# A decoder step with its loops written out, a two-pass gate projection, and the first pair's small work moved into a projection

## The diff under test

The three loops (two in the FFNs, one over pairs) become Python loops, on every engine that has them, so that each step and pair has its own instructions with constants in the waits. The gate's high weights (16 columns) and low weights (from column 32) stand beside each other in one weight tile, with 48 columns. One matmul with XH and one with XL then take the place of three; the low weights meet XL as well. VectorE reads the two groups of rows and adds them. The decay products move from behind the values' job to its seventh step (of eight); the first pair's operands (`decode_queries`, `queries_lo`, `keys_lo`) and the decay's copy move ahead of the values' eviction `v_in`.

```diff
+GLO = 32
...
+        def gate_rows(lo):
+            w = WH[:, J_FG % 2, 0:KT * (GLO + NH)].rearrange("p (k m) -> p k m", m=GLO + NH)
+            return w[:, :, lo:lo + NH]
...
+            if first == J_FG:
+                nc.scalar.activation(gate_rows(0), gate_raw(), ACT.Copy).then_inc(w_hi, 1)
+                return
...
-            with sp.Fori(1, FSTEPS - 1) as step:
+            for step in range(1, FSTEPS - 1):
                 ffn(0, step)
...
-            job(pe, J_FG, 0, 0, XH, XL, before_k=stream_ready(2), m=NH)
+            pe.wait_ge(w_ready, J_FG + 1)
+            pe.wait_ge(acc_read, J_FG - 1)
+            for k in range(KT):
+                stream_ready(2)(k)
+                w = WH[:, J_FG % 2, k * (GLO + NH):(k + 1) * (GLO + NH)]
+                for y, part in ((XH, 0), (XL, 1)):
+                    for ch in range(3):
+                        mm = nc.tensor.matmul(psum[0:GLO + NH, ch, 0:CH], w, y[:, k, ch * CH:(ch + 1) * CH],
+                                              start=(k == 0 and part == 0), stop=(k == KT - 1 and part == 1),
+                                              skip_group_check=True)
+            mm.then_inc(job_done, 1)
...
-            job(pe, J_QKV + 2, 0, 0, XH, XL)
-
-            pe.wait_ge(acc_read, J_QKV + 3)
-            pe.wait_ge(b_const, 16 * B_CONSTS)
-            pe.wait_ge(lnx, 1)
-            (three matmuls into S_ps)
+            def decay_rows(k):
+                if k != KT - 2:
+                    return
+                pe.wait_ge(acc_read, J_QKV + 2)
+                pe.wait_ge(b_const, 16 * B_CONSTS)
+                pe.wait_ge(lnx, 1)
+                (the same three matmuls)
+            job(pe, J_QKV + 2, 0, 0, XH, XL, before_k=decay_rows)
...
-            nc.vector.tensor_tensor(thirds(zf), psum[0:NH, 0:3, 0:CH], thirds(RS[0:NH, :]),
+            nc.vector.tensor_tensor(thirds(zf), psum[0:NH, 0:3, 0:CH], thirds(RS[0:NH, :]), ALU.mult)
+            nc.vector.tensor_tensor(thirds(lf), psum[GLO:GLO + NH, 0:3, 0:CH], thirds(RS[GLO:GLO + NH, :]),
                                     ALU.mult).then_inc(acc_read, 1)
             dve.wait_ge(acc_read, J_FG + 1)
             dve.wait_ge(b_const, 16 * B_CONSTS)
-            nc.vector.tensor_scalar(zf, zf, bfg[:, 0:1], None, ALU.add).then_inc(fg_step, 1)
+            nc.vector.scalar_tensor_tensor(zf, zf, bfg[:, 0:1], lf, ALU.add, ALU.add).then_inc(fg_step, 1)
...
-            dve.wait_ge(lf_out, 16)
-            v_in(0, 0)
-            dve.wait_ge(df_mm, 1)
-            nc.vector.tensor_copy(DFc[:, :], S_ps[:, 0:DK]).then_inc(df_rd, 1)
-            dve.wait_ge(qx_zero, 2)
-            dve.wait_ge(f_out, 32 * FSTEPS)
...
-                if c == 0:
-                    decode_queries(0, 0)
-                    queries_lo(0, 0, 0)
-                    keys_lo(0, 0, 0)
-                else:
-                    v_in(c, t)
+                v_in(c, t)
+                if c > 0:
                     add_halves(c - 1, t, NQB - 1)
...
-            over_pairs(dve, pair)
+            dve.wait_ge(qx_zero, 2)
+            dve.wait_ge(f_out, 32 * FSTEPS)
+            decode_queries(0, 0)
+            queries_lo(0, 0, 0)
+            keys_lo(0, 0, 0)
+            dve.wait_ge(df_mm, 1)
+            nc.vector.tensor_copy(DFc[:, :], S_ps[:, 0:DK]).then_inc(df_rd, 1)
+            dve.wait_ge(lf_out, 16)
+            over_pairs(pair)
...
-def over_pairs(eng, pair):
-
-    pair(0, 0)
-    with eng.Fori(0, (NHP - 4) // 2) as t:
-        pair(1, t)
-        pair(2, t)
-    for c in range(NHP - 3, NHP):
+def over_pairs(pair):
+
+    for c in range(NHP):
         pair(c, 0)
```

More of the change, by code:

```diff
@@ L354, in load_weights, with gate_raw @@
             sp.dma_start(WR[:, par, 0:n], src).then_inc(raw_ld[par], 16)
+        def gate_raw():
+            return WR[:, J_FG % 2, 0:KT * NH].rearrange("p (k m) -> p k m", m=NH)
+        def gate_rows(lo):
+            w = WH[:, J_FG % 2, 0:KT * (GLO + NH)].rearrange("p (k m) -> p k m", m=GLO + NH)
+            return w[:, :, lo:lo + NH]
         def hi_weights(act, first, per=0, step=0):
@@ L375, in lo_weights @@
             dve.wait_ge(w_hi, J + 1)
+            if first == J_FG:
+                nc.vector.tensor_tensor(gate_rows(GLO), gate_raw(), gate_rows(0).bitcast(F32),
+                                        ALU.subtract).then_inc(w_ready, 1)
+                return
             nc.vector.tensor_tensor(WL[:, par, 0:n], WR[:, par, 0:n], WH[:, par, 0:n].bitcast(F32),
@@ L625, in pair @@
                     keys_twice(c + 1, t, 0)
-            over_pairs(sp, pair)
+            over_pairs(pair)
             sp.wait_ge(t_done, UNITS * NHP - 2)
@@ L703, in pair @@
                         gain(J_QKV + 3 * c + r, 6, t)
-            over_pairs(pool, pair)
+            over_pairs(pair)
             sum_squares(pool, 3)
@@ L866, in ffn_layer @@
                 ffn(L, 0, False)
-                with act.Fori(1, FSTEPS - 1) as step:
+                for step in range(1, FSTEPS - 1):
                     ffn(L, step, False)
@@ L969, in o_split_hi @@
                 nc.scalar.activation(YO[:, d, 0, :], X[:, d, :], ACT.Copy).then_inc(o_hi, 1)
-            over_pairs(act, pair)
+            over_pairs(pair)
             act.wait_ge(pv_done, PVS * NHP)
@@ L1091, in ffn_layer @@
                 ffn(L, 0, head=True)
-                with pe.Fori(1, FSTEPS - 1) as step:
+                for step in range(1, FSTEPS - 1):
                     ffn(L, step)
@@ L1104, in _ @@
             nc.tensor.transpose(psum[0:NS, 7, 0:NH], VS[0:NH, SEQ:T], ident[0:NH, 0:NH]).then_inc(lnt, 1)
-            job(pe, J_QKV + 2, 0, 0, XH, XL)
-            pe.wait_ge(acc_read, J_QKV + 3)
-            pe.wait_ge(b_const, 16 * B_CONSTS)
-            pe.wait_ge(lnx, 1)
[L1110 to L1115, removed]
+            def decay_rows(k):
+                if k != KT - 2:
+                    return
+                pe.wait_ge(acc_read, J_QKV + 2)
+                pe.wait_ge(b_const, 16 * B_CONSTS)
+                pe.wait_ge(lnx, 1)
+                nc.tensor.matmul(S_ps[:, 0:DK], LP[:, 0, :, :].rearrange("p b h -> p (b h)"), C0[:, :],
+                                 start=True, stop=False, skip_group_check=True)
+                nc.tensor.matmul(S_ps[:, 0:DK], LP[:, 1, :, :].rearrange("p b h -> p (b h)"), C1[:, :],
+                                 start=False, stop=False, skip_group_check=True)
+                nc.tensor.matmul(S_ps[:, 0:DK], LNX[:, :, :].rearrange("p b h -> p (b h)"), CN[:, :],
+                                 start=False, stop=True, skip_group_check=True).then_inc(df_mm, 1)
+            job(pe, J_QKV + 2, 0, 0, XH, XL, before_k=decay_rows)
             def pair(c, t):
@@ L1291, in o_k_step @@
                 return k_step(k, J_O % 2, J_O % 2, YOH, YOL, KT)
-            over_pairs(pe, pair)
+            over_pairs(pair)
             for k in range(1, KT):
@@ L1580, in ffn_layer @@
                 ffn(L, 0, False)
-                with dve.Fori(1, FSTEPS - 1) as step:
+                for step in range(1, FSTEPS - 1):
                     ffn(L, step, False)
```

## The computation

```python
def shared_kv(x, p):
    h = rmsnorm(x, p["norm_kv_g"])
    proj = jnp.einsum("btd,de->bte", h, p["w_kv"])           # 1024 x (1024 + 1024 + 16)
    k, v = proj[..., :hd], proj[..., hd:2 * hd]
    logf = log_sigmoid(proj[..., 2 * hd:] + p["b_forget"])   # one gate for each of 16 heads

# attention: logit[t,s] = q_t.k_s/sqrt(64) + F[t] - F[s], s <= t, F = cumsum(logf), softmax, times v
# the 8 sequences also see 256 cached keys, with cached logf

def conv_ffn(x, p, l, prev):                                  # twice, d_ff = 3072
    proj = jnp.einsum("btd,de->bte", rmsnorm(x, p["norm_f_g"][l]), p["w_f_in"][l])
    gate, up = proj[..., :D_FF], proj[..., D_FF:]
    gate, conv_new = causal_dwconv(gate, prev, w, b)
    return x + jnp.einsum("btf,fd->btd", gelu(gate) * up, p["w_f_out"][l])
```

## Baseline

| | |
|---|---|
| time, median of 3 | 2786.46 us (2786.32 to 2790.73) |
| time of the profiled execution | 2786.68 us |
| its span | 2784.9 us |
| TensorE matmul busy | 2722.1 us, 98% |
| VectorE, ScalarE, GpSimd busy | 50%, 30%, 4% |
| chain that ended last | TensorE 86%, VectorE 7%, ScalarE 3%, issue 3% |

### Profiler output for the unedited kernel

One profiled execution on the slowest core, in us unless ns is written; L12 is line 12 of the kernel. 1 busy time (PEld: TensorE's weight loads), 2 busy tenths in 40 slices (PEclk: granted clock), 3 DMA queues, 4 the chain that ended last, 5 costly groups with the idle time before them and its releaser, 6 DMA issues.

```text
span 2784.9 us, 40986 instructions
## 1 busy us (share of the span) xinstructions
PE 2722.1 (98%) x16951; PEld 2655.4 (95%) x16951; DVE 1396.5 (50%) x1947; ACT 840.0 (30%) x1270; POOL 120.2 (4%) x82
## 2 busy tenths in 40 slices
PE   8999999999999999999999999889999999999998
PEld 8999999999999999988888999789999999999998
DVE  6876354244245245357666666655542442442444
ACT  6765311111111012334444444443211110111121
POOL 1000100000000000310000000001000000000000
PEclk9999999999999999999999999899999999999999
DMA  3113111111111111132223233111111111111112
GB/s 135 40 39 105 44 46 45 49 46 45 49 46 39 54 46 39 54 100 89 86 79 96 87 98 100 54 46 39 54 37 56 46 37 57 41 42 56 40 44 80
DMA packets 91331, 166.32 MB, mean 60 GB/s; under 512 B 18066, under 2 KB 55154, under 8 KB 91026
## 3 DMA queue, kind: packets, MB, share of 16 engines
q1 hardware_dynamic: 91154, 163.72, 19.2%
HBM read 141.60 MB, written 13.70 MB: 56 GB/s over the span
## 4 chain that ended last, share of the span: by engine, by line
PE 86%; DVE 7%; ACT 3%; issue 3%; DMA 0%; DVEq 0%; SPq 0%; ACTq 0%
PE psum L385 73%; PE psum L1142 3%; PE psum L1249 2%; DVE SB L1709 2%; DVE PTL L1727 1%; PE psum L1230 1%; PE psum L1216 1%; PE psum L1189 1%; PE psum L1171 1%; ACT PTH L951 1%; DVE SB L1719 1%; ACT SB L928 1%; DVE QHL L1659 0%; DVE X L1686 0%; DVE X L1836 0%
## 5 line engine op out<-in xcount | busy, mean ns | idle before, releaser
L367 ACT ACTIVATE WH<-WR 128x1024 fp32r<-128x1024 f32 (+2 forms) x217 | 215.3, 992 | 1034.7 <-PE psum L385 1021.1
L385 PE MATMUL psum<-XH,WH 128*128 128x352 f32 x2400 | 519.5, 324 | 1.9 <-issue 1.9
L385 PE MATMUL psum<-XH,WL 128*128 128x352 f32 x2400 | 517.2, 323 | 0.0
L385 PE MATMUL psum<-XL,WH 128*128 128x352 f32 x2400 | 516.7, 323 | 0.0
L385 PEld LDWEIGHTS psum<-XH,WL 128*128 128x128 f32 x2400 | 410.3, 187 | 1.6
L385 PEld LDWEIGHTS psum<-XH,WH 128*128 128x128 f32 x2400 | 406.8, 188 | 4.1 <-issue 2.5
L385 PEld LDWEIGHTS psum<-XL,WH 128*128 128x128 f32 x2400 | 405.7, 187 | 1.6
L1568 DVE TENSOR_TENSOR X<-psum,X 128x1056 f32<-128x1056 f32 x63 | 79.2, 1258 | 371.2 <-PE psum L385 371.2
L376 DVE TENSOR_TENSOR WL<-WR,WH 128x1024 fp32r<-128x1024 f32 (+2 forms) x217 | 245.9, 1133 | 9.5 <-ACT WH L367 9.5
L385 PE MATMUL psum<-FYH,WH 128*128 128x352 f32 x1134 | 245.3, 324 | 0.0
L385 PE MATMUL psum<-FYH,WL 128*128 128x352 f32 x1134 | 244.4, 323 | 0.0
(11 more groups left out here) (255 smaller groups left out, 3822.0 us busy)
## 6 DMA issues: line engine op xcount, KB each, us to landing
WR<-in_wfi SPq DMA_DIRECT2D x96, 512.0 KB, 3.5
WR<-in_wfo SPq DMA_DIRECT2D x64, 384.0 KB, 3.0
WR<-in_wa SPq DMA_DIRECT2D x24, 512.0 KB, 3.6
WR<-in_wqkv SPq DMA_DIRECT2D x24, 512.0 KB, 4.0
X<-in_xT SPq DMA_DIRECT2D x16, 528.0 KB, 6.0
CC<-in_ck SPq DMA_DIRECT2D x128, 64.0 KB, 1.9
CC<-in_cv SPq DMA_DIRECT2D x128, 64.0 KB, 1.9
out_k<-KS SPq DMA_DIRECT2D x8, 528.0 KB, 2.7
```

What stands on the lines that cost most here:

```text
L367: nc.scalar.activation(WH[:, par, 0:n], WR[:, par, 0:n], ACT.Copy).then_inc(w_hi, 1)
L385: mm = nc.tensor.matmul(psum[0:m, 3 * slot + c, 0:CH], w, x[:, k, c * CH:(c + 1) * CH], start=(k == 0 and part == 0), stop=(k == nk - 1 an ...
```

## Forecast, written ahead of the run

TensorE was taken to bound the kernel, its matmuls busy for 98% of the span. Terms 3.95 + 1.3 + 3.1 = 8.4 us, plus half a microsecond, gave 2786.5 - 8.9 = 2777.5 us, range 2772 to 2783 us.

## On the chip

The kernel needs nearly the same time, 0.49% less.

The changed kernel takes 2776.39 us (median of 5 runs, 2770.61 to 2777.72). The kernel before took 2787.41 us in the same comparison (5 runs, 2786.32 to 2790.73). The ratio is 0.9951, with a 95% interval from 0.9940 to 0.9963: faster by about half a per cent. The prediction was 2777.5 us.

The account below looks back on a forecast made before the run.

Parts of the forecast that it names:

- The gaps where the loops go back: Two FFN loops and the pair loop: TensorE's idle 1.17, 0.76 and 2.02 us at each return go, 3.95 us.
- Waits inside the looped pairs: Inside the looped pairs: constants may shorten some waits, for which half a microsecond was added.
- The first pair's small work: Ahead of the first pair: waits of 1.78 and 1.10 us go, decay products remain; 3.1 us counted with short pauses.
- The gate job: Gate: 48 matmuls for 72 save 3.8 us; TensorE then waits some 2.5 us for values' low weights, leaving 1.3 us.
- The other side: Four once looped pairs: straight code changes TensorE's rhythm with VectorE, each takes 80.3 us; costs 9.7 us, about 2788 us.

## Review

### Why the prediction was right in sum and wrong in one step

The main cause of the measured gain is that the loops are written out. This alone took the kernel before from 2787.46 to 2778.45 us, and the whole change from 2787.41 to 2776.39 us. Of the rest, the moved small work (the decay products and the first pair's operands, now done during the values' projection) gives some 3 us, and leaving out the gate's third pass gives nothing or costs a little.

- **The gaps where the loops go back (forecast 3.95 us): right.** All three issue gaps (1.17, 0.76 and 2.02 us) are gone in the changed kernel. They come back (0.85, 1.09 and 2.03 us) where the loops are put back into the changed kernel. At all nine ways back in the three traced kernels with loops, a 16 KB packet of the DMA queue for instructions starts 2.6 to 3.0 us before the first matmul of the next turn; at the same places of the five kernels without loops there is none. So the gap goes with a fetch of instructions; that it is the fetch that TensorE waits for is argued from this timing. The Trainium skill, "Runtime: NRT & Kernel Launch", section "Instruction fetch mechanics", says that a taken branch to instructions that aren't held must fetch them by DMA before execution goes on. The trace agrees, with those packets and gaps of 0.76 to 2.22 us behind them.
- **Waits inside the looped pairs (forecast half a microsecond): right in kind, too small.** In the four looped pairs TensorE waited 6.2 us for the low parts of the probabilities, and 4.3 us at the same 12 places with the loops written out, where each wait for a semaphore has a constant in place of a value worked out from the loop's counter. TensorE's matmul there started 0.13 us after its operand was ready in the loop and 0.05 us after it written out (0.9 us over the 12 places), and ScalarE, one step ahead in the same chain, also started some 0.08 us later in the loop. That the value from the counter is what delays them is the likely reading; written-out code with such values wasn't run. With the 2.0 us gap this is most of the 4.16 us by which those pairs fell (311.48 to 307.32 us). With 1.38 and 1.04 us in the FFNs the loops make 6.6 us in the traces, where the forecast had 4.45.
- **The first pair's small work (forecast 3.1 us): right.** With the three-pass gate and the loops written out in both, the way from the values' projection to the first decode logits took 16.36 us with the small work behind the projection and 13.69 us with it inside; in the kernel before it was 16.71 us, so 2.7 to 3.0 us. The three small products stayed, the two waits (1.78 and 1.10 us) went.
- **The gate job (forecast 1.3 us left of 3.8): wrong.** The forecast saw that TensorE would reach the values' projection before its low weights were ready, because the chain on VectorE starts only when the cached log forget values have landed. It put the wait at 2.5 us; it was 3.24 us, mainly because those values came 23.57 us after the job's start instead of 23.09 us and the addition behind them took 1.35 us, not 1.25 us. It missed what follows: TensorE's granted clock fell to 0.5 during that idle time, at about 1205.7 us, and stayed there until about 1212.5 us, so that the first 5.5 us of the projection ran at half clock. This cost 2.4 us: the projection and small work took 16.13 us, and 13.69 us at full clock. The stretch from the gate to the first decode logits took 52.72 us with two passes and 50.88 us with three, in kernels that are otherwise the same. The two-pass gate alone, in the kernel before, left the time where it was (2788.38 against 2788.94 us, ratio 0.9994 to 1.0014, which alone would not exclude the forecast 1.3 us), and its trace shows 54.58 us for this stretch against 53.90. With the wait filled by 18 matmuls that compute nothing, the clock stayed at 1.0 and the stretch fell to 50.64 us. With the values' weights prepared ahead of the chain, the 3.9 us of the shorter job were all there at the start of the projection, and 2.06 us were lost to the next wait; the kernel took 2774.20 us. The Trainium skill, "TensorE: Matmul & The Clock Gate", section "Part 1: The HAM clock gate (the "warmup" mystery)", says that an idle array falls to half rate and works on at it for a time. The traces agree: 0.5 was granted from 2.0 us into the 3.24 us of idleness on, and 1.0 throughout where the gap was filled.
- **The other side (straight code changes the rhythm of the four looped pairs and costs 9.7 us, 2788 us in all): did not happen.** The four pairs took 306.67 us, 4.8 us less than before.

The total came out near the forecast because errors cancelled: the loops gave about 2 us more, and the gate about 3 us less (a cost of 1.84 us instead of a gain of 1.3 us). Besides, the profiled first pair lost some 3 us less to the half clock (4.8 before, 1.7 after), which the forecast didn't have, and which is in good part luck. About half of it is the fall behind the group of 32 small matmuls, which lasted 6.8 us before and 3.4 us after. In the kernel with the small work moved and the old gate the first pair lost 3.4 us, and with the loops alone written out 1.7 us. The other half is a second fall in the kernel before, from 1226.3 to 1229.7 us, right behind the two waits that the moved work takes away. The gate-alone kernel, which keeps these waits, has it too (1226.7 us); the kernel with the loops alone has the waits and no such fall; none of the five kernels with the work moved has one. So the moved work may be worth up to 1.7 us more than its 2.7 to 3.0 us where that fall would come; three traces with the waits are too few to say. Why the fall behind the small matmuls lasts 3.4 us in one pair and 6.8 us in the next wasn't tried. These losses are also why the kernels with and without the short gate (2776.39 and 2775.23 us) are told apart by their traces only.

### What to carry to other kernels

On an engine that is busy for 98% of the span, look at the places where a hardware loop goes back, and compare the waits in a looped body with those of the same body written out: both were worth something here (3.95 us and 1.9 us in the traces), and both stood in the trace of the kernel before. A shorter job on the bounding engine is worth only what the next operand's arrival allows, so follow the chain that makes that operand before counting the gain. Where the engine would idle for some microseconds, count the matmuls behind the gap at the half clock too, or prepare the operand earlier, together with what the wait after it needs.

### What was not expected of the hardware

- Work that computes nothing did not cost time: 18 extra matmuls in a 3.24 us gap made the stretch from the gate to the logits 2.1 us shorter (52.72 to 50.64 us), since the granted clock stayed at 1.0.
- When the clock falls at such a gap, and for how long, varies. It fell 2.0 us into the wait of 3.24 us and stayed low for 6.8 us; 3.2 us into the wait of 3.38 us (two-pass gate alone) for 3.4 us; and in the kernel with the loops put back only 0.5 us after the end of its 3.07 us wait, with matmuls already running, also for 3.4 us. A wait of 2.06 us ahead of the logits was followed by no loss beyond the usual 1.7 us of a pair.
- The clock also falls while TensorE is busy: behind 32 matmuls with 8 columns each, 1.7 to 4.4 us after the first of them, in the first seven pairs of all eight traces. Each fall costs 1.7 or 3.4 us.
- Matmuls with 48 and with 16 columns of weights start at the same distance, three every 0.48 us, as those with 128 do.
